# Sparse attention's value products: 512 columns in one product, and weights that stay on chip

### Which function is being tuned?

```
def cd_mix(h, w_in, ...):
    cq, ck, cv, c_lr, c_gate, dq, dk, dv, iq, ik, iw = split_cols(h @ w_in, CD_SPLITS)
    ...
    kv_rows = jnp.stack([dk, dv.reshape(dshp)], axis=2)          # dv: 1056 tokens x 512 features, K = 1024
    ...
def select_keys(scores, q_pos, topk):
    s = jnp.where(key_pos[None, None, :] <= q_pos[None, :, None], scores, -jnp.inf)
    vals, idx = lax.top_k(s, topk)
```

### Which lines change?

The buffers now hold the high and low parts of all 512 columns (twice the space for parts). The raw weights come as four chunks of two K tiles by 512 columns, 512 KB each, through two raw buffers. A token tile is one run of 24 products of 512 columns into one PSUM bank, in place of two runs of 24 products of 256 columns. VectorE makes all low parts and then starts the rounds; the rounds and masks are as before.

```diff
 def dsa_value_products(nc, S, dvS, dv_new, keys):
+    CHUNKS = KD // 2
     with ExitStack() as ctx:
-        W = Weights(nc, ctx, "dv")
-        product, kept, round_step = add_sems(nc, "dv_product", "dv_kept", "topk_step_dv")
+        raw = ctx.enter_context(nc.sbuf_tensor("w_dv", [P, 2, 2, BANK], F32))
+        parts = Parts(nc, ctx, "w_parts_dv", [KD, BANK])
+        loaded = add_sems(nc, "dv_loaded0", "dv_loaded1")
+        hi_made, lo_made, product, kept, round_step = add_sems(nc, "dv_hi_made", "dv_lo_made", "dv_product", "dv_kept", "topk_step_dv")
         vps = S.ps[:, 3072:4096].rearrange("p (b c) -> p b c", b=2)
+        w = S.d["w_in_cd"][0].rearrange("(k p) m -> p k m", p=P)[:, :, DV_:DV_ + BANK]
+        chunk = lambda part, m: part[:, 2 * m:2 * m + 2, :]
         block = ctx.enter_context(nc.Block())
 
         @block.sync
         def _(sp):
-            load_weight_pairs(sp, W, KD, 2, *w_pairs(S.d["w_in_cd"][0], DV_))
+            for m in range(CHUNKS):
+                if m >= 2:
+                    sp.wait_ge(lo_made, m - 1)
+                sp.dma_start(raw[:, m % 2], w[:, 2 * m:2 * m + 2, :]).then_inc(loaded[m % 2], 16)
 
         @block.tensor
         def _(pe):
-            value_products(pe, S, W, vps, product, kept, 2, 0, token_tile)
+            for t in range(QT + 1):
+                rows = P if t < QT else TS
+                if t >= 2:
+                    pe.wait_ge(kept, t - 1)
+                for k in range(KD):
+                    if t == 0 and k % 2 == 0:
+                        pe.wait_ge(lo_made, k // 2 + 1)
+                    for i, (x, v) in enumerate(passes(S.h, parts)):
+                        last = pe.matmul(vps[0:rows, t % 2, :], token_tile(0, t, x[:, k, :]), v[:, k, :], start=k == 0 and i == 0, stop=k == KD - 1 and i == 2)
+                last.then_inc(product, 1)
 
         @block.scalar
         def _(act):
-            for j in range(2):
-                W.high(act, j, 1, KD)
-            keep_values(act, W, vps, lambda g, t: (dvS[:, t] if t < QT else dv_new)[:, g * GW:(g + 1) * GW], product, kept, 2, 0)
+            for m in range(CHUNKS):
+                act.wait_ge(loaded[m % 2], 16 * (m // 2 + 1))
+                act.activation(chunk(parts.hi, m), raw[:, m % 2], ACT.Copy).then_inc(hi_made, 1)
+            for t in range(QT + 1):
+                act.wait_ge(product, t + 1)
+                act.activation(dvS[:, t, :] if t < QT else dv_new[:, :], vps[0:P if t < QT else TS, t % 2, :], ACT.Copy).then_inc(kept, 1)
 
         @block.vector
         def _(dve):
-            for j in range(2):
-                dve.sem_inc(W.lo_made[j], 1)
-                W.low(dve, j, 1, KD)
-            for j in range(2):
-                W.low(dve, j, 2, KD)
+            for m in range(CHUNKS):
+                dve.wait_ge(hi_made, m + 1)
+                dve.tensor_tensor(chunk(parts.lo, m), raw[:, m % 2], chunk(parts.hi, m), ALU.subtract).then_inc(lo_made, 1)
             rounds = keys.ROUNDS - keys.BESIDE_PRODUCTS - keys.BESIDE_GLA - keys.BESIDE_SAMPLE
             keys.start(dve, round_step)
             with dve.Fori(0, rounds) as i:
```

### What did one profiled run look like?

How to read it: one execution, slowest core, us unless ns; L and a number is a source line. 1 busy time by engine, 2 the same in 40 slices (tenths; PEclk the granted TensorE clock), 3 DMA queues, 4 the chain that set the end, 5 groups by cost and what they waited for, 6 DMA issues and landing times. The chain is left out here.

```text
span 3474.6 us, 48158 instructions
## 1 busy us (share of the span) xinstructions
PE 3067.6 (88%) x19729; PEld 2821.2 (81%) x19729; DVE 1680.5 (48%) x2392; ACT 912.6 (26%) x1421; POOL 142.0 (4%) x100
## 2 busy tenths in 40 slices
PE   6899879799999999986998453779879999999998
PEld 5898856599999999983998343645649999999998
DVE  3299444643313323426998695555334332332332
ACT  3145235332211111223111412246313320111110
POOL 0022100000000000000221000000110000000000
PEclk8999989899999999996999555889879999999999
DMA  4338145211111111121110001050542111111112
GB/s 142 109 114 278 52 134 176 96 52 42 48 42 48 39 50 44 42 78 32 49 42 19 8 2 46 4 171 13 190 171 68 47 45 45 43 46 45 48 40 71
DMA packets 277879, 246.38 MB, mean 71 GB/s; under 512 B 29553, under 2 KB 252754, under 8 KB 275674
## 3 DMA queue, kind: packets, MB, share of 16 engines
q1 hardware_dynamic: 263701, 198.94, 19.0%
q10 hardware_dynamic: 10054, 32.66, 2.7%
q0 software_dynamic: 4000, 13.11, 1.0%
HBM read 216.09 MB, written 62.44 MB: 80 GB/s over the span
## 5 line engine op out<-in xcount | busy, mean ns | idle before, releaser
L234 PE MATMUL ps<-h_given,w_parts_given 128*128 128x352 f32 x6048 | 979.8, 323 | 0.0
L234 PEld LDWEIGHTS ps<-h_given,w_parts_given 128*128 128x128 f32 x6048 | 979.0, 188 | 0.0
L234 PE MATMUL ps<-hidden_ffn,w_parts_given 128*128 128x352 f32 x4176 | 683.2, 325 | 21.0 <-DVE w_parts_given L210 21.0
L234 PEld LDWEIGHTS ps<-hidden_ffn,w_parts_given 128*128 128x128 f32 x4176 | 681.4, 189 | 22.0 <-issue 21.9
L210 DVE TENSOR_TENSOR w_parts_given<-w_given,w_parts_given 128x1024 fp32r<-128x1024 f32 (+2 forms) x154 | 181.9, 1181 | 626.2 <-ACT w_parts_given L206 626.2
L206 ACT ACTIVATE w_parts_given<-w_given 128x1024 fp32r<-128x1024 f32 (+2 forms) x154 | 158.0, 1026 | 913.4 <-PE ps L234 869.0
L1779 DVE TENSOR_TENSOR home<-home,ps 128x1056 f32<-128x1056 f32 (+1 forms) x64 | 80.2, 1254 | 429.7 <-PE ps L234 405.7
L234 PE MATMUL ps<-h_given,w_parts_cd 128*128 128x352 f32 x1152 | 188.6, 326 | 10.4 <-POOL w_parts_cd L210 10.4
L234 PEld LDWEIGHTS ps<-h_given,w_parts_cd 128*128 128x128 f32 x1152 | 188.3, 190 | 10.5 <-issue 10.5
L2234 DVE MATCH_REPLACE8 work<-best,work 128x1024 f32<-128x1024 f32 (+2 forms) x192 | 165.4, 864 | 0.0
L2227 DVE MAX8 best<-work 128x8 f32<-128x1024 f32 (+2 forms) x192 | 154.8, 865 | 0.0
(11 more groups left out here) (416 smaller groups left out, 3448.2 us busy)
## 6 DMA issues: line engine op xcount, KB each, us to landing
w_given<-in_w_ffn_gate SPq DMA_DIRECT2D x44, 512.0 KB, 3.9
w_given<-in_w_ffn_up SPq DMA_DIRECT2D x44, 512.0 KB, 3.9
kv_early<-in_cache_dsa_kv SPq DMA_DIRECT2D x60, 256.0 KB, 3.8
w_given<-in_w_ffn_down SPq DMA_DIRECT2D x32, 448.0 KB, 3.8
w_cd<-in_w_in_cd SPq DMA_DIRECT2D x20, 512.0 KB, 4.0
w_qk<-in_w_in_ab SPq DMA_DIRECT2D x18, 512.0 KB, 4.1
x_spill<-home SPq DMA_DIRECT2D x2, 4224.0 KB, 13.6
home<-x_spill SPq DMA_DIRECT2D x2, 4224.0 KB
```

Of the source, the lines that this page charges most:

```text
L234: last = pe.matmul(S.ps[:, j * 1536 + at:j * 1536 + at + size], w[:, k, j, :], x[:, k, t:t + size], start=k == 0 and n == 0, stop=k == kt ...
```

### How long did it take before?

| | before |
|---|---|
| time, median of 3 runs | 3480.56 us (3479.82 to 3484.65) |
| profiled execution, span | 3474.6 us |
| PE busy in the span | 3067.6 us (88%) |
| DVE busy | 1680.5 us (48%) |
| ACT busy | 912.6 us (26%) |
| L759 products for `dv` (x432) | 54.9 us busy, 38.9 us idle before them |
| L234 dense products `ps<-h_given` (x6048) | 979.8 us busy |

### What was expected?

VectorE's rounds were taken to end the old block, TensorE the new one, 20 us earlier. With 2 us from the head norms: 3480.6 - 20 - 2 = 3458 us, 8 in 10 between 3451 and 3465.

### Did it help?

Change in run time: -0.8%.

| | before | after |
|---|---|---|
| time, median of 4 runs each | 3480.19 us | 3453.28 us (3450.63 to 3454.36) |
| ratio of the times | | 0.992, 95% interval 0.9906 to 0.9934 |
| profiled execution, span | 3474.6 us | 3451.9 us |
| block, first weight load to first square of the head norms | 84.8 us | 61.7 us |
| head norms, first square to the next stage's first store | 35.6 us | 33.7 us |

The change is faster, by 0.8%: the interval of the ratio is 23 to 33 us, and the medians stand 26.9 us apart. The two profiled executions differ by 22.7 us. So some 4 us of the 26.9 stand in no stage of these two traces: the kernel before took between 3469 and 3488 us in its other runs, with medians of 3478.09 and 3476.22 us on two chips. The block went from 84.8 us (2156.91 to 2241.70) to 61.7 us (2157.09 to 2218.80), which is 23.1 us less, and the head norms took 2.0 us less.

What follows compares the result with a forecast made beforehand.

Steps and rivals of the forecast that it cites:

- VectorE set the end before; TensorE sets it after: Value-product block: VectorE's rounds ended it at 2241.40; after the change TensorE ends it, copy at 2221, 20 us earlier.
- The low parts are ready between 2173 and 2176: Weight loads: two more chunks behind the second tile's 2166.74 put the last low part there; VectorE ends at about 2215.
- A product of 512 columns takes about 230 ns: TensorE's value products: from the dense stage's 161 ns per 352 columns; 24 products take 5.5 us.
- The half clock at the start costs 2 us in either kernel: Start of the value products: TensorE's half clock costs about 2 us both before and after the change.
- The way to a slower kernel that was feared most: First tile's four bursts keep the clock at half; eight tiles take 88 us, not 44; kernel 3503 us; slower 0.03.
- Head norms 2 us shorter, since TensorE comes warm: Head norms: TensorE no longer idles 15.28 us before them and comes warm from the products; gain put at 2 us.
- Nothing after the norms changes: Stages behind the head norms: no change in time.

### Why was the prediction right, and where its steps were off?

The kernel was forecast at 3458 us, 22 us under 3480.6, and took 3453.28, 26.9 us under the 3480.19 of the kernel before in the same comparison; ratio 0.992 (0.9906 to 0.9934). Of the 4.9 us of gain that the forecast lacked, the block explains about 3; the rest is not placed, and it is within what the kernel before varied from run to run (3469 to 3488 us in all its runs).

The main cause: before, VectorE could start the last three top-k rounds only after it had made the second group's low parts. Those waited for TensorE's whole first group, since the buffer for the parts held only one group, so VectorE stood idle for 28.9 us and then ended the block with 41.1 us of rounds and masks. With all parts on chip, the rounds start at 2171.6 in place of 2200.3. Two runs show it from both sides. The changed kernel with nothing but the start of the rounds put back to 2202.2 took 3482.18 us against 3478.09 of the kernel before (ratio 1.0012, 1.0001 to 1.0022), its block 85.7 us against 84.8: all of the gain was gone. The kernel before with two rounds moved ahead of those low parts took 3459.64 us (ratio 0.994, 0.9924 to 0.9957), its block 71.2 us.

- **VectorE set the end before; TensorE sets it after.** Right. VectorE is done at 2212.75, TensorE at 2217.87, and with TensorE held back until all weights were there the block grew by 6.5 us though VectorE was as early after the first load.
- **The low parts are ready between 2173 and 2176.** Too late: the last one ended at 2171.67. The forecast took 2166.74, when the second old load was there, as the time at which a second load can be there. But that load had been held back for 4.9 us by a signal that stood behind the first low part; in the changed kernel the second chunk was taken up at 2162.28, 4.5 us earlier. With that signal moved in the kernel before, the second load was there 1.7 us behind the first and the block took 81.1 us in place of 84.8. The two further chunks took as long as the top of what was allowed for them: the last low part ended 9.4 us after the second chunk was there, where the forecast had 6.3 to 9.3. The third load went out only at 2163.30, when a raw buffer was free. This step, the time at which the second load is there, is why the block ended 2 to 3 us ahead of the forecast: at 2218.5 in place of 2221.
- **A product of 512 columns takes about 230 ns.** It took 233 (198 products in 46.15 us); the dense stage's 161 ns for 352 columns scale to 234. Two products of 256 columns are hardly dearer: cutting each in two made the long run 47.25 us and the block 62.4 us in place of 61.7. The Trainium skill, page "TensorE: Matmul & The Clock Gate", section "Wait — 56ns, not 53.3ns?", gives 215.7 ns from start to start for back-to-back products of 512 columns at full clock. The trace has 233 ns for these f32 products, and the measurement decides.
- **The half clock at the start costs 2 us in either kernel.** Wrong. In the changed kernel the 12 products at a mean granted clock of 0.60 end at 2168.11, and TensorE then still waits 1.17 us for the third chunk, so the low clock is covered by the load. Made to start after the load, TensorE ran its first 6 us at 0.51 and lost 2.7 us. The kernel before had it at the start of both groups (0.52 and 0.53), but only the first of them stood ahead of VectorE's rounds, which ended the block. The forecast's sum didn't use this term. The way to a slower kernel that was feared most, that a first tile fed in bursts would keep the clock at half through the stage, didn't happen: it was 1.00 from 2169.2 on. The same page, section "What's actually happening", says that the clock is either 1.2 or 2.4 GHz and that idling throttles it; the 0.51 and 1.00 of these windows agree, and 0.60 is a mean over both.
- **Head norms 2 us shorter, since TensorE comes warm.** Right: 2.0 us (35.6 to 33.7), and their first 24 products took 7.37 us at a clock of 1.00 in place of 10.04, the first 4 us of which ran at 0.50. In all eight traces the two go together: 35.6 to 36.4 us in the four with a low clock at the start of the norms, 33.7 to 33.8 in the four with a full one. But the full clock isn't certain: the kernel with 256 columns came to the norms after 2.25 us of idling, as the changed one did after 2.24, and its first 24 products took 9.06 us.
- **Nothing after the norms changes.** True of the program. In the profiled pair the stage that stores keys and values took 15.2 us (2252.47 to 2267.66) against 13.7 before and in all six experiments, so that is this one execution. The last stage, from its first copy to its last store, took 14.1 against 11.8; its code is the same in all runs. It took 11.8 us in four experiments and 13.6 and 14.5 in two others. The three traces with products of 512 columns are the longer ones and the five with 256 columns the shorter, so it isn't shown that the change has no part in it. Counted to the end of the span, this stage was 1.0 us longer than before (16.7 against 15.7). With the 1.5 us of the store stage that is why the spans of the profiled pair differ by 22.7 us and not by the 25 of block and norms.

How the 23.1 us of the block come about: the order of the rounds alone, 13.6 us; the second slot freed at the start on top of it, 3.1 us (68.1 us); resident weights with chunks and wide products, the other 6.3 us. In that last step TensorE starts 2.3 us earlier after the first load was issued (6.23 against 8.57 us), idles 1.6 us less on the way (1.94 against 3.59) and is busy 2.6 us less (52.60 against 55.17), of which the changed kernel with 256-column products gives about 1 us to the width; ScalarE's longer last copy takes back 0.2. The rest of the busy time fits a second group's start at half clock, which the changed kernel doesn't have: 216 products take 27.31 us there and would take 25.7 at 119 ns each. That part is an estimate and was not tested by itself.

### What carries over to other kernels?

When an engine has background work of its own and also serves a pipeline, look at what stands ahead of that work in its program: here one wait for a pipeline step held back 41 us of work that used none of the weights. Moving two rounds ahead of the wait brought 13.6 of the block's 23.1 us with no new buffer, and the wide products by themselves brought about 1 us. Signals that free a buffer belong ahead of the first use of any other buffer; one that stood behind a low part held a load back by 4.9 us, which looked like a slow transfer until the queue's own waits were read. That was worth 3 to 4 us of the block, and too little to see in the time of the whole kernel.

### What did the runs show of the hardware?

- TensorE's clock did not fall while the engine stood still for 2.0 to 3.6 us; where it fell, it fell after the products had begun again. Between the two groups of the kernel before it was 1.00 through the 3.59 us without products and 0.53 over the next 3.6 us. In the five traces with a short pause ahead of the head norms it was full through the pause. After pauses of 2.03 to 2.25 us it stayed full in four traces (24 products in 7.37 us), and in one, after 2.25 us, it was 0.66 over the next 2 us (9.06 us). So what a short pause costs varies from run to run, and a full clock in the pause doesn't promise one behind it.
- Rows of 512 bytes and of 2 KB make little difference for two loads of 512 KB: ScalarE took up the second 1.7 us behind the first with the short rows and 1.3 us behind with the long ones (2160.96 and 2162.28).
- The last stage of stores took 11.8 to 14.5 us with the same code, and the block began anywhere from 2153.5 to 2160.8 us into the span behind the same code. That is as much as some of the steps measured here, so the length of the block in the trace is the sharper measure, though each is of one execution.
